# Up projections with the weights stationary, and high and low features side by side in one product

## What was changed

The features' high and low parts lie in one tile, `HA`, so that one moving operand of 2 x 256 columns holds both. Feed-forward first halves and conv up projections now use the same product, `across`: 128 columns of high weights stay, and one matmul of 512 moving columns gives high x high in the first 256 columns of a PSUM bank and high x low in the second; the low weights times high features add to the second. A block is one unit, 256 output columns. ScalarE copies the second halves to SBUF, VectorE adds the first halves to them and frees the accumulator. In the feed-forwards the row rate is turned into a row on all partitions (`DIAG`, a product with ones, `RB`), which VectorE multiplies in; the hidden values need no transposes. The first two blocks of each stage are computed together, first all products of the first half of the features, then of the second, and in the feed-forwards the product for the rates stands between the two. In the conv loop VectorE and ScalarE handle each half block with its own sum, and the SiLU and the product with it are shifted against the taps. The host packs the units in the new order.

```diff
-        HA_hi, HA_lo = sb("HA_hi", [P, KT, T], F32R), sb("HA_lo", [P, KT, T], F32R)
+        HA = sb("HA", [P, 2, KT, T], F32R)
+        HA_hi, HA_lo = HA[:, 0, :, :], HA[:, 1, :, :]
...
+        def hidden_of(b):
+            return TF[:, b % 2, :].rearrange("p (a n) -> p a n", a=2)
...
+            def across_hi(u, b, tiles):
+                for k in tiles:
+                    for m in range(2):
+                        mm(ACC[b % 2][:, m, :].rearrange("p (a n) -> p a n", a=2),
+                           w_hi[:, u % SPLIT, 256 * k + P * m:256 * k + P * m + P], HA[:, :, k, :],
+                           start=k == 0, stop=False)
+
+            def across_lo(u, b, tiles):
+                for k in tiles:
+                    for m in range(2):
+                        last = mm(ACC[b % 2][:, m, T:2 * T],
+                                  w_lo[:, u % SPLIT, 256 * k + P * m:256 * k + P * m + P], HA_hi[:, k, :],
+                                  start=False, stop=k == KT - 1)
+                return last
+
+            def across(n=1, mid=None, between=None):
+
+                for i in range(n):
+                    pe.wait_ge(sem[f"acc_free{(st['b'] + i) % 2}"], c.next(f"acc_free{(st['b'] + i) % 2}"))
+                ready = [c.next("lo_ready") for _ in range(n)]
+                for h in range(n):
+                    if h and between:
+                        between()
+                    for i in range(n):
+                        tiles = range(KT // n * h, KT // n * h + KT // n)
+                        if h == 0:
+                            pe.wait_ge(sem["hi_ready"], ready[i])
+                        if n > 1 and i == 0:
+                            for g in range(2):
+                                if g and h == 0 and mid:
+                                    mid()
+                                need_features(1)
+                                across_hi(st["u"], st["b"], tiles[2 * g:2 * g + 2])
+                        else:
+                            across_hi(st["u"] + i, st["b"] + i, tiles)
+                        if h == 0:
+                            pe.wait_ge(sem["lo_ready"], ready[i])
+                        last = across_lo(st["u"] + i, st["b"] + i, tiles)
+                        if h == n - 1:
+                            last.then_inc(sem["unit_done"], 1)
+                st["u"] += n
+                st["b"] += n
+
             def swiglu(after=True):
 
-                def hidden(b):
-                    pe.wait_ge(sem["hid_ready"], c.next("hid_ready"))
-                    turn(HID[:, b % 2, :, :], 2)
-
-                block_wide(HA_hi, HA_lo, fresh=True, mid=lambda: raw_half(1))
-                with c.loop(5, {"lo_ready": 4, "acc_free0": 1, "acc_free1": 1, "hid_ready": 2, "tp_free0": 1, "tp_free1": 1}):
-                    for b in (1, 2):
-                        block_wide(HA_hi, HA_lo)
-                        hidden(b - 1)
+                across(2, mid=lambda: raw_half(1), between=lambda: row_rates(0))
+                with c.loop(5, {"lo_ready": 4, "acc_free0": 2, "acc_free1": 2}):
+                    for b in range(4):
+                        across()
                 d = down((lambda: raw_half(0)) if after else None)
...
-                block_across(fresh=True)
-                with c.loop(5, {"lo_ready": 4, "acc_free0": 1, "acc_free1": 1}):
-                    for b in (1, 2):
-                        block_across()
+                across(2)
+                with c.loop(5, {"lo_ready": 4, "acc_free0": 2, "acc_free1": 2}):
+                    for b in range(4):
+                        across()
                 d = down()
...
+                def low_half(dst):
+                    act.wait_ge(sem["unit_done"], e.reached(1))
+                    act.activation(dst, e.pair()[:, :, T:2 * T], ACT.Copy).then_inc(sem["half_copied"], 1)
+
                 def gate(b):
-                    act.wait_ge(sem["unit_done"], e.reached())
-                    acc = e.pair()
-                    for t in range(NT):
-                        last = act.activation(HID[:, b % 2, t, :], acc[:, t, 0:256], ACT.Silu, scale=RN[:, t:t + 1])
-                    last.then_inc(sem["sil_ready"], 1)
-
-                gate(0)
-                split(2)
+                    act.wait_ge(sem["g_ready"], c.next("g_ready"))
+                    act.activation(HID[:, b % 2, :, :], HID[:, b % 2, :, :], ACT.Silu).then_inc(sem["sil_ready"], 1)
+
+                def hidden(b, dst):
+                    act.wait_ge(sem["hv_ready"], c.next("hv_ready"))
+                    act.activation(dst, hidden_of(b), ACT.Copy).then_inc(sem["hi_feat"], 1)
+
                 if last:
                     row_squares(1, XN[:, 0, :])
-                with e.loop(5, {"land0": 32, "land1": 32, "tp_ready": 2}) as i:
-                    for b in (1, 2):
+                with e.loop(5, {"land0": 32, "land1": 32, "g_ready": 2, "hv_ready": 2}) as i:
+                    for b in range(2):
+                        low_half(HID[:, b % 2, :, :])
+                        split(1)
                         gate(b)
-                        feature_hi(FT_hi[:, bass.ds(i * 4 + 2 * (b - 1), 2), :])
-                        split(2)
-                feature_hi(FT_hi[:, 20:22, :])
+                        low_half(hidden_of(b))
+                        split(1)
+                        hidden(b, FT_hi[:, bass.ds(i * 4 + 2 * b, 2), :])
+                low_half(HID[:, 0, :, :])
+                split(1)
+                gate(10)
+                low_half(hidden_of(10))
+                split(1)
+                hidden(10, FT_hi[:, 20:22, :])
...
-                def conv(b, dyn=None):
-
-                    act.wait_ge(sem["unit_done"], e.reached())
-                    acc = e.pair()
-                    if dyn is None:
-                        act.activation(US[:, 0, :, :], acc[:, :, :], ACT.Copy)
-                        act.drain().then_inc(e.acc_free(), 1)
-                        acc = US[:, 0, :, :]
-                    for h in range(2):
-                        bank = acc[:, h, :]
-                        for k in range(2):
-                            col = tile(b, h, k, dyn)
-                            last = act.activation(CV[:, b % 2, 2 * h + k, :], bank[:, T * k:T * k + T], ACT.Identity,
-                                                  scale=CW[:, 1, col], bias=CW[:, 3, col])
-                        last.then_inc(sem["cv_ready"], 1)
+                def conv(b, h, dyn=None):
+
+                    u = US[:, b % 2, h, :].rearrange("p (a n) -> p a n", a=2)
+                    act.wait_ge(sem["unit_done"], e.reached(1))
+                    act.activation(u, e.pair()[:, :, T:2 * T], ACT.Copy).then_inc(sem["half_copied"], 1)
+                    split(1)
+                    act.wait_ge(sem["u_sum"], c.next("u_sum"))
+                    for k in range(2):
+                        col = tile(b, h, k, dyn)
+                        last = act.activation(CV[:, b % 2, 2 * h + k, :], u[:, k, :], ACT.Identity,
+                                              scale=CW[:, 1, col], bias=CW[:, 3, col])
+                    last.then_inc(sem["cv_ready"], 1)
 
                 def gate(b):
                     act.wait_ge(sem["cv_conv"], c.next("cv_conv"))
@@ -1659,19 +1670,17 @@
                     act.wait_ge(sem["hv_ready"], c.next("hv_ready"))
                     act.activation(dst, HV[:, b % 2, :, :], ACT.Copy).then_inc(sem["hi_feat"], 1)
 
-                with e.loop(5, {"land0": 32, "land1": 32, "cv_conv": 2, "hv_ready": 2}) as i:
+                conv(0, 0)
+                conv(0, 1)
+                gate(0)
+                with e.loop(5, {"land0": 32, "land1": 32, "u_sum": 4, "cv_conv": 2, "hv_ready": 2}) as i:
                     for b in (1, 2):
-                        conv(b - 1, i)
-                        split(1)
-                        gate(b - 1)
-                        split(1)
+                        conv(b, 0, i)
                         hidden(b - 1, FT_hi[:, bass.ds(i * 4 + 2 * (b - 1), 2), :])
-                conv(10)
-                split(2)
-                gate(10)
-                split(2)
+                        conv(b, 1, i)
+                        gate(b)
...
+                for t in range(NT):
+                    ts(DIAG[:, t, :], ident(), RN[:, t:t + 1], None, ALU.mult)
+                dve.drain().then_inc(sem["diag_ready"], 1)
+                dve.wait_ge(sem["rb_ready"], c.next("rb_ready"))
+                dve.tensor_copy(RB[:, 0, :], M[0][:, 0:T])
                 if last:
                     dve.wait_ge(sem["ctx_land"], c.next("ctx_land", 16))
                     dve.drain().then_inc(sem["norm_ready"], 1)
                     row_rates(1)
-                with e.loop(5, {"hi_ready": 4, "sil_ready": 2, "hi_feat": 2, "tp_ready": 2}) as i:
-                    for b in (1, 2):
-                        hidden(b)
-                        f = bass.ds(i * 4 + 2 * (b - 1), 2)
```

(132 more changed lines are left out.)

## The computation

```python
def swiglu_ffn(h, w_gu, w_down):
    gate, up = jnp.split(h @ w_gu, 2, axis=-1)
    return (jax.nn.silu(gate) * up) @ w_down

def conv_ffn(t, w_up, w_conv, b_conv, w_down):
    n, half = t.shape[1], CONV_W // 2
    u = t @ w_up
    up = jnp.pad(u, ((0, 0), (half, half), (0, 0)))
    acc = b_conv
    for tap in range(CONV_W):              # 3 taps over positions
        acc = acc + up[:, tap:tap + n] * w_conv[tap]
    a, g = jnp.split(acc, 2, axis=-1)
    return (jax.nn.silu(g) * a) @ w_down
```

## Baseline

| | |
|---|---|
| median of 3 runs | 2687.6 us (2685.32 to 2689.28) |
| profiled execution | 2686.26 us, span 2684.5 us |
| TensorE matmul busy | 2575.2 us (96%) |
| VectorE busy | 1685.4 us (63%) |
| ScalarE busy | 1360.2 us (51%) |
| granted TensorE clock, mean | 0.987 of full |
| chain that ended last | PE 84%, DVE 6%, DMA 4%, ACT 4% |
| weight units read | 367 of 1 MB, 174 GB/s over the span |
| in a stretch of conv blocks (2510 to 2614 us) | PE busy all the time, DVE 83.19 us, ACT 72.12 us of 104 |
| in a stretch of feed-forward blocks (40 to 150 us) | PE busy all the time, DVE 64.76 us, ACT 52.46 us of 110 |

### Profiler output for the unedited kernel

The page is one execution under the profiler, slowest core; times in us unless marked ns, Lnnn a source line. Parts: engine busy times, 40 slices in busy tenths (PEclk is TensorE's granted clock), DMA queues, the critical chain, the costliest instruction groups (busy, mean ns, idle before and its releaser), DMA issues.

```text
span 2684.5 us, 47893 instructions
## 1 busy us (share of the span) xinstructions
PE 2575.2 (96%) x19443; PEld 2141.5 (80%) x19443; DVE 1685.4 (63%) x1913; ACT 1360.2 (51%) x1603; POOL 80.6 (3%) x113
## 2 busy tenths in 40 slices
PE   8999888999999999989999999998999999998998
PEld 6888567887888887567878888757998998876996
DVE  5546646765545546657665555687776876455774
ACT  5434434635435444434545445475764764465663
POOL 0002000000000002001000000000000000011000
PEclk9999999999999999999999999999999999989999
DMA  5447743544454449554545544402545444533453
GB/s 215 190 180 250 261 152 128 204 171 174 188 204 169 181 182 321 192 172 147 197 175 190 193 179 174 172 1 110 191 186 204 170 186 174 197 117 108 157 187 126
DMA packets 77710, 474.82 MB, mean 177 GB/s; under 512 B 9359, under 2 KB 13565, under 8 KB 27249
## 3 DMA queue, kind: packets, MB, share of 16 engines
q1 hardware_dynamic: 64656, 437.42, 44.3%
q0 software_dynamic: 8288, 30.93, 3.4%
q10 hardware_dynamic: 4608, 4.20, 0.6%
HBM read 463.81 MB, written 2.13 MB: 174 GB/s over the span
## 4 chain that ended last, share of the span: by engine, by line
PE 84%; DVE 6%; DMA 4%; ACT 4%; issue 1%; DVEq 1%; ACTq 0%; POOL 0%; SPq 0%; POOLq 0%
PE ACC L481 76%; PE MM L481 3%; DMA raw<-wstream 2%; PE TP L619 2%; PE TP L481 2%; DVE w_lo L1719 2%; ACT w_hi L1202 1%; DMA ADW<-wada 1%; PE TP L1021 1%; ACT XX L1358 1%; DVE ST L2256 0%; DVE TM L2019 0%; DVE PR L2268 0%; DMA COL<-cols 0%; PE TP L822 0%
## 5 line engine op out<-in xcount | busy, mean ns | idle before, releaser
L1719 DVE TENSOR_TENSOR w_lo<-raw,w_hi 128x2048 fp32r<-128x2048 f32 (+2 forms) x371 | 835.8, 2273 | 358.1 <-ACT w_hi L1202 343.2
L1202 ACT ACTIVATE w_hi<-raw 128x2048 fp32r<-128x2048 f32 (+2 forms) x371 | 698.9, 1903 | 412.8 <-DMA raw<-wstream 334.2
L481 PE MATMUL ACC<-w_hi,HA_hi 128*128 128x512 f32 (+2 forms) x1504 | 590.2, 393 | 8.2 <-DVE HA_lo L1791 6.3
L481 PE MATMUL ACC<-w_hi,HA_lo 128*128 128x512 f32 (+2 forms) x1504 | 584.4, 390 | 0.1
L481 PE MATMUL ACC<-w_lo,HA_hi 128*128 128x512 f32 (+2 forms) x1504 | 376.1, 388 | 0.0
L481 PEld LDWEIGHTS ACC<-w_hi,HA_hi 128*128 128x128 f32 x1504 | 283.9, 189 | 67.6 <-issue 10.5
L481 PEld LDWEIGHTS ACC<-w_hi,HA_lo 128*128 128x128 f32 x1504 | 284.0, 189 | 56.3 <-issue 0.3
L481 PEld LDWEIGHTS ACC<-w_lo,HA_hi 128*128 128x128 f32 x1504 | 281.2, 188 | 58.0
L481 PE MATMUL ACC<-HA_hi,w_hi 128*128 128x256 f32 x1056 | 257.2, 284 | 0.0
L481 PE MATMUL ACC<-HA_lo,w_hi 128*128 128x256 f32 x1056 | 256.9, 283 | 0.0
L481 PE MATMUL ACC<-w_hi,FT_hi 128*128 128x512 f32 x616 | 241.3, 392 | 0.0
(11 more groups left out here) (347 smaller groups left out, 3244.5 us busy)
## 6 DMA issues: line engine op xcount, KB each, us to landing
raw<-wstream SPq DMA_DIRECT2D x367, 1024.0 KB, 4.9
ADW<-wada SPq DMA_DIRECT2D x56, 512.0 KB, 3.8
ADW<-wada SPq DMA_DIRECT2D x20, 1024.0 KB, 14.6
BC<-vecs POOLq DMA_DIRECT2D x14, 512.0 KB, 5.8
BIAS<-toe ACTq DMA_DIRECT2D x32, 128.0 KB, 2.8
BC<-mod_scr POOLq DMA_DIRECT2D x6, 512.0 KB, 5.1
MU<-mus POOLq DMA_DIRECT2D x2, 1280.0 KB, 11.8
WA<-lora POOLq DMA_DIRECT2D x2, 1024.0 KB, 10.2
```

Source lines behind the costliest of these rows:

```text
L481: return pe.matmul(*a, skip_group_check=True, **k)
L1202: act.activation(w_hi[:, s, 0:w], unit[:, 0:w], ACT.Copy).then_inc(sem["hi_ready"], 1)
L1719: dve.tensor_tensor(w_lo[:, s, 0:w], unit[:, 0:w], w_hi[:, s, 0:w].bitcast(F32), ALU.subtract).then_inc(sem["lo_ready"], 1)
```

## Expected

The prediction took TensorE to set the time before, and VectorE's chain with ScalarE to set the conv blocks after. It wrote 2687.6 - 25 + 50 + 22, less some overlap at stage ends, as 2745 us, range 2700 to 2785.

## Measured

Run time went up by 3.0%.

The kernel after the change takes 2774.4 us (median of 4 runs, 2767.6 to 2783.3), against 2688.4 us before (4 runs): a ratio of 1.0305, 95% interval 1.0279 to 1.0330. That is 86 us slower.

A forecast was written before the change was run, and what follows sets the result against it.

The forecast's parts named there:

- TensorE's saving: Feed-forward and conv blocks: 11.1 us without transposes, from 11.35 and 11.5 us; saves 11 us and 14 us.
- VectorE held in the steady feed-forward blocks: Steady feed-forward loop: VectorE has about 9.5 us of work in 11.1 us, so it holds.
- The conv block: Conv up projections: VectorE's 11.5 us of work plus waiting for SiLU, copy and split give about 13 us, against 11.5 before.
- The forecast of 50 us: Conv blocks: TensorE, only two half blocks ahead, waits 1.5 us in each of 33 blocks, 50 us.
- The wait for the rates: Start of each feed-forward: TensorE waits for the row of rates, 7 us in the first, 5 in three others, 22 in all.
- The sum: Whole kernel: 2687.6 - 25 + 50 + 22, less some overlap at the ends of stages, makes 2745 us.
- less some overlap: Ends of stages: an overlap, given no size, to be taken off the total before the stated 2745 us.
- The strongest way to the other side: Conv blocks stay on TensorE at 11.1 us, rates arrive nearly in time, kernel takes 2668 us; chance of faster 0.10.

## Afterwards

### Why the prediction was right, and where its steps were off

**The outcome and its cause.** The forecast was slower, 2745 us in a range of 2700 to 2785; measured were 2774.4 us against 2688.4, 86 us more. The main cause is the chain between VectorE and ScalarE in the conv up projections. The new product leaves each result in two halves that must be added, which gives VectorE two more instructions of 0.69 us a block, and the copy ahead of the sum stands in ScalarE's program behind the SiLU, which waits for VectorE's last tap. The block went from 11.5 us, TensorE's pace, to 12.69 us, this chain's pace. The three conv first halves took 33.8 us more and the second halves behind them 15.7 us more, together 49.5. With one of VectorE's two taps left out (1.9 us a block) TensorE set the pace again at 11.1 us, and all of the 49.5 was gone: 2714.3 us in place of 2774.4. With the copy and the weight split put ahead of the SiLU, the same work took 34 us less (2740.5 us). Of the rest of the 86 us, 19.5 are in the feed-forwards by the traces, and some 17 lie around the stages.

**TensorE's saving, right.** The forecast had both kinds of block at 32 x 0.227 + 32 x 0.12 = 11.1 us. The trace shows half blocks 5.56 us apart, in the feed-forwards and, with one tap less, in the conv blocks too. That the two moving parts of 256 columns lie in different places of the tile cost nothing to speak of: 16 such matmuls in 3.82 us are 0.229 us apart, where the forecast had 0.227. VectorE held in the steady feed-forward blocks, as forecast: no wait for it is seen there.

**The conv block, right in mechanism, near in size.** Forecast was 13 us a block, measured 12.69: VectorE's work was put at 11.5 us and is 11.3, its waits at 1.5 us and are 1.4 (1.21 for SiLU and copy, 0.19 for the split). The forecast of 50 us is met by 49.5, but not in the way it was worked out. 33 blocks with 1.2 us more than the 11.5 of before would be 39 us; 33.8 are seen in the first halves, since TensorE makes the first few half blocks of a stage without a wait. The other 15.7 us come behind the stage and were not worked out in the forecast: the down projection's products for the next accumulator wait 3.35 us for VectorE's last sum, three times, and the matmuls right after start 0.43 us apart in place of 0.23, at half clock. That a smaller loss in the blocks and one that was left out make the forecast's 50 is in part luck.

**The wait for the rates, right.** Forecast 22 us, measured 24.7 (8.6, 6.7, 4.2 and 5.2 us). (The 9.3 us from the last features to the end of the two weight splits, on which it rested, are 9.2 by the rows; nothing hangs on it.) The row of rates is asked for after 5.6 us of products, and before the change nobody asked for it until a block was through. What the wait drags along was left out: the clock falls to half after each of the four, and the granted clock of these first halves was 0.96 to 0.97 where before it was 0.99 to 1.00. The forecast had 22 - 11 = 11 us for the feed-forwards; they took 19.5 us more (21.9 in the first halves, 2.4 less in the second), which is 8.5 us beyond it. That the wait could be taken away by asking later was my belief in the experiment, and wrong: with the rates made after the first two blocks, only 11 us came back, since the accumulators are freed behind the same row: 11.1 us of wait for them and 3.8 for the rates stood there in place of 24.7.

**The sum, wrong in two places.** It took off 14 us for 33 conv blocks at TensorE's 11.1 us, and also charged the same blocks for taking 13 us. A block set by VectorE cannot also give back TensorE's saving. Without that term the sum is 2687.6 - 11 + 50 + 22 = 2749 us. And the terms as they were written, -25 + 50 + 22, make 2735, not 2745: the words "less some overlap" stand before a number that is larger. The two slips go in opposite directions, and the forecast ended 4 us below the corrected 2749: that it lost so little by them is luck.

**What the sum left out.** About 25 us between 2749 and 2774: the 8.5 us in the feed-forwards, and some 17 in the rest, whose instructions are the same and which the forecast had at nothing. In the profiled execution the rest took 27.9 us more than before, but that execution was the slowest of the four, 9 us above their median: its stretch between the first feed-forward and the second took 425 us, where it was 411 before and 411 to 414 in the five other kernels with the feed-forward part. In those five the rest took 13 to 18 us more than before, at mean clocks of 0.978 to 0.981.

Some 10 us of the 27.9 have a cause that the trace lets one read: the first two blocks of a stage are computed together and ask for both accumulators before the first matmul, where before one was enough. Ahead of five of the seven stages TensorE now stands 1.4, 1.8, 1.9, 4.0 and 1.4 us, until VectorE has read out the accumulator of the stage before. At the start of the first conv stage VectorE reads it until 1924.50:

```profile
1923.27 1.23 DVE L2450 TENSOR_TENSOR XN<-ACC,BC 128x1024 f32<-128x1024 f32 x1
...
1924.59 2.90 PE L485 MATMUL ACC<-HA,w_hi 128*128 128x512 f32 x6 [4.03 <-issue]
```

No such wait is there before, and with the conv part undone it is gone at the conv stages. That the second accumulator is the cause is read from this order and from the program; no run asked for one alone. What is left goes together with a lower mean granted clock, 0.975 against 0.987: by (1 - clock) x 2 x span, TensorE was at half clock for an estimated 140 us after and 70 us before. Part of the half clock follows the waits for the rates, as the matmuls after the 8.59 us wait show (8 in 3.35 us, later 8 in 2.00), and part the waits behind the conv stages. Why it also falls more often in the untouched stages of small matmuls, no run here takes apart; that stays open.

**The strongest way to the other side** was that SiLU and copy hide behind VectorE's splits and the conv blocks stay with TensorE. That needed VectorE's own chain below 11.1 us. It is 11.3 us by the change's rows and 11.4 to 11.7 us a block with the waits taken out, so this way was shut by the amount of work alone: with copy and split ahead of the SiLU the conv first halves only came level with before, 381.0 us against 381.1.

### What to carry to other kernels

When a product is made cheaper by leaving its result in parts, price the adding on the engines that read it, in the stage where they are busiest: here 0.4 us a block was saved on TensorE, and two sums of 0.69 us, 0.9 with the gap behind each, put VectorE's chain past it. Write down for one block which engine waits for which, once around; two engines with fixed programs that hand values back and forth form one chain, and its length is not in anybody's busy share (VectorE was busy 80% of the time while it set the pace). If a wait is moved by reordering, look which instruction stands behind it next: one instruction put forward gave 0.4 us a block, two gave 1.2.

### What the runs showed of the hardware that I had not expected

- A wait of TensorE costs more than its length. After 8.59 us of standing, matmuls of 512 columns ran at half clock, eight in 3.35 us in place of 2.00. In the four first halves with such a wait (4.2 to 8.6 us) the granted clock was 0.96 to 0.97, before 0.99 to 1.00.
- ScalarE's table loads depend on the order in which functions follow each other in the loop: with the copy put between the taps' scaling and the SiLU, two loads of 1.28 us came up in every second block, where the change as it stood had none in the blocks shown. The page "ScalarE: Activation LUTs" of the Trainium skill (What ACT_TABLE_LOAD costs) gives 1283 ns for a load, and the trace agrees. It adds a drain of about 1380 ns for a switch; the traces here do not show it, since the next activation begins 1.30 us after the load's start.
